# A hybrid decoder step on 8 cores: conditioning matmuls of 512 columns, and decode values with two heads' queries per matmul

**Trace summary.** How to read it: one execution, slowest core, us unless ns; L and a number is a source line. 1 busy time by engine, 2 the same in 40 slices (tenths; PEclk the granted TensorE clock), 3 DMA queues, 4 the chain that set the end, 5 groups by cost and what they waited for, 6 DMA issues and landing times.

```text
span 357.4 us, 6849 instructions; the slowest of 8 cores (346.1 to 357.4 us)
## 1 busy us (share of the span) xinstructions
PE 318.9 (89%) x2478; PEld 228.5 (64%) x2478; DVE 221.7 (62%) x340; ACT 180.1 (50%) x254; POOL 79.1 (22%) x86
## 2 busy tenths in 40 slices
PE   2777687989999999987989899999999999999992
PEld 0633376748678598866778565665455566667892
DVE  2133683687788587012535452568799778787882
ACT  1512442455375655126526240645687887866741
POOL 1000088001364463540653444000010000000000
PEclk9985599999999999998999989999999999999998
DMA  7999999999998997672565999786999999999911
GB/s 175 312 318 359 323 302 337 268 332 333 316 326 281 306 325 280 210 174 108 143 214 164 286 309 259 281 300 211 313 316 341 333 339 339 344 336 350 381 44 33
DMA packets 18580, 98.45 MB, mean 275 GB/s; under 512 B 3735, under 2 KB 3996, under 8 KB 9076
## 3 DMA queue, kind: packets, MB, share of 16 engines
q1 hardware_dynamic: 12708, 79.98, 68.2%
q0 software_dynamic: 5840, 18.04, 16.8%
HBM read 96.87 MB, written 1.14 MB: 274 GB/s over the span
## 4 chain that ended last, share of the span: by engine, by line
PE 57%; DMA 14%; DVE 8%; issue 7%; ACT 5%; another core or an unknown queue 4%; SPq 1%; POOL 1%; DVEq 0%; ACTq 0%; POOLq 0%
PE bank L643 21%; DMA ring<-in_weights 11%; PE bank L625 9%; PE bank L624 9%; PE bank L569 4%; DMA pages<-in_pages_k,idx 3%; DVE ring_r L409 3%; PE bank L785 2%; ACT arena L966 2%; PE bank L665 2%; PE bank L603 1%; ACT high_r L396 1%; DVE arena_r L409 1%; PE bank L740 1%
## 5 line engine op out<-in xcount | busy, mean ns | idle before, releaser
L624 PE MATMUL bank<-arena_r,high_r 128*128 128x260 f32 x224 | 61.6, 296 | 2.0 <-DVE ring_r L377 1.6
L625 PE MATMUL bank<-arena_r,high_r 128*128 128x260 f32 x224 | 59.2, 286 | 1.4 <-issue 1.4
L538 POOL DMA_INDIRECT pages<-in_pages_k,idx x32 | 37.0, 1156 | 90.6 <-PE bank L785 49.8
L643 PE MATMUL bank<-ring_r,arena_r 128*72 128x512 f32 (+2 forms) x148 | 51.9, 351 | 0.0
L643 PE MATMUL bank<-high_r,arena_r 128*72 128x512 f32 (+2 forms) x184 | 50.1, 360 | 0.1
L624 PEld LDWEIGHTS bank<-arena_r,high_r 128*128 128x128 f32 x224 | 43.0, 192 | 9.3 <-issue 9.3
L966 ACT ACTIVATE arena<-bank 128x512 f32<-128x512 f32 (+7 forms) x55 | 24.2, 481 | 44.1 <-remote 13.8
L625 PEld LDWEIGHTS bank<-arena_r,high_r 128*128 128x128 f32 x224 | 42.9, 192 | 1.0 <-issue 1.0
L538 POOL DMA_INDIRECT pages<-in_pages_v,idx x32 | 32.6, 1019 | 45.3 <-PE bank L665 34.2
L966 ACT ACTIVATE arena<-arena 128x523 f32<-128x523 f32 (+6 forms) x41 | 23.5, 590 | 31.1 <-DVE arena L1553 11.3
L643 PE MATMUL bank<-pages_r,arena_r 128*72 128x512 f32 (+1 forms) x136 | 36.3, 355 | 1.0 <-DVE arena_r L409 0.5
(11 more groups left out here) (263 smaller groups left out, 552.2 us busy)
## 6 DMA issues: line engine op xcount, KB each, us to landing
ring<-in_weights SPq DMA_DIRECT2D x56, 1024.0 KB
arena<-in_weights SPq DMA_DIRECT2D x13, 1024.0 KB, 16.4
vtk<-in_weights SPq DMA_DIRECT2D x3, 1024.0 KB
arena<-in_x_feat SPq DMA_DIRECT2D x2, 1040.0 KB, 8.8
arena<-in_gains SPq DMA_DIRECT2D x2, 288.0 KB
pages<-in_pages_k,idx POOLq DMA_INDIRECT x32
pages<-in_pages_v,idx POOLq DMA_INDIRECT x32
near<-bias_table POOLq DMA_DIRECT2D x2, 192.0 KB, 14.1
```

The lines of the kernel that those rows point to most:

```text
L538: pool.indirect_dma_start(pages[:, g % 2, q * TP:(q + 1) * TP], None, src, bass.IndirectOffsetOnAxis(idx[:, page:page + 1], 0)).then_inc(l ...
L624: mm(b0[0:m, 0:HF], w_[:, f, c0:c0 + m], x[:, f, 0:HF], start=st, stop=en)
L625: ins = mm(b1[0:m, 0:HF], w_[:, f, c0:c0 + m], x[:, f, HF:T], start=st, stop=en)
L643: ins = mm(out, x_[:, f, m0:m0 + m], w_[:, j, :], start=start and j == 0 and k == 0, stop=stop and j == len(fs) - 1 and k == 2)
```

**Old kernel.**

- median of 3 runs: 361.63 us
- the three: 372.56, 354.85, 361.63 us
- profiled execution: 358.92 us, span 357.4 us on its slowest core (others from 346.1 us)
- TensorE (PE) busy: 318.9 us, 89% of the span, mean granted clock 0.958
- weight loads (PEld): 228.5 us, 64%
- VectorE (DVE) / ScalarE (ACT) / GpSimd (POOL): 221.7 / 180.1 / 79.1 us
- HBM read: 96.87 MB, 274 GB/s over the span
- chain that ended last: PE 57%, DMA 14%, DVE 8%, issue 7%, ACT 5%

**Task.**

```python
def _modulation(c, w, b):
    m = (jax.nn.silu(c) @ w + b)[:, None, :]
    return jnp.split(m, 6, axis=-1)
...
def _diff_combine(o, lam, subln_g, lam_init):
    d = o[..., 0, :] - lam * o[..., 1, :]
    d = d * lax.rsqrt(jnp.mean(d * d, axis=-1, keepdims=True) + EPS) * subln_g.astype(F32)
...
    def page_step(carry, xs):
        phys, p_idx = xs
        kp = cache_k[layer, phys]
        vp = cache_v[layer, phys]
        k_pos = p_idx * PAGE_SIZE + jnp.arange(PAGE_SIZE)
        s = jnp.einsum('bqhjd,bkhjd->bhjqk', qf, kp.astype(F32)) * scale
        s = s + _rel_bias(rel_table, q_pos, k_pos)[:, None]
        return _online_step(carry, s, vp), None
...
    o = acc / l[..., None]
```

**Patch.** The 24 ada slots now hold 512 rows of w by 512 columns instead of 1024 rows by 256, so that a slot is 4 matmuls of 512 columns, one in each row band; the bytes are the same. The decode values now take two matmuls a page instead of four: 32 factor columns are the 16 live ones of two heads, against the 256 value columns of both, and even and odd pages go to different halves of bank 6's rows. Half of each 32 x 256 result (one head's factors with the other's values) is not used. The copy out of bank 7 drops the zero columns, and pT is half as large. Since the rows of bank 6 are now in another order, the reciprocals are permuted by one more matmul ("turn_d", one column, through bank 7) before dsel is built from them; it is put between turn_vs and att_v on TensorE. The constants grow by a 128 x 128 permutation, o_sb is 256 wide, and modbc has three rows of D instead of four.

```diff
...
-K_HOT8, K_IOTA, K_N = 502, 518, 519
+K_HOT8, K_IOTA, K_PERM, K_N = 502, 518, 519, 647
...
-    ("val", 4), ("turn_vs", 0), ("att_v", 0), ("seg", 0), ("pvt", 5), ("state", 0), ("val", 5), ("y", 0), ("pvt", 6), ("gmod", 0), ("att_t", 2),
+    ("val", 4), ("turn_vs", 0), ("turn_d", 0), ("att_v", 0), ("seg", 0), ("pvt", 5), ("state", 0), ("val", 5), ("y", 0), ("pvt", 6), ("gmod", 0), ("att_t", 2),
...
-    ("tok", 1), ("tok", 2), ("tok", 3), ("tok", 4), ("turn_vs", 0), ("seg", 0), ("att_w", 3), ("decay", 0), ("state", 0), ("gate", 0), ("ssd", 0),
+    ("tok", 1), ("tok", 2), ("tok", 3), ("tok", 4), ("turn_vs", 0), ("turn_d", 0), ("seg", 0), ("att_w", 3), ("decay", 0), ("state", 0), ("gate", 0), ("ssd", 0),
...
-        return [("w_ada", 0, n * IT, IT)]
+        return [("w_ada", n % 2 * D // 2, n // 2 * 2 * IT, 2 * IT)]
...
-        pT = at(A_XP + 3104, 2, IP * P)
+        pT = at(A_XP + 3104, 2, IP * 64)
...
-        modbc = sb("modbc", [OWN, 4, D])
+        modbc = sb("modbc", [OWN, 3, D])
...
-        dsel, o_sb = sb("dsel", [P, H * DT]), sb("o_sb", [P, VD])
+        dsel, o_sb = sb("dsel", [P, H * DT]), sb("o_sb", [P, 2 * VD])
...
-                w = slot(n).rearrange("p (k c) -> p k c", k=KT)
-                cols = slice(j % 2 * IT, (j % 2 + 1) * IT)
-                for f in range(KT):
-                    r = 32 * (f % 4)
-                    ins = mm(bank[r:r + 2, cols], cT[:, 2 * f:2 * f + 2], w[:, f, :], start=(f < 4 and not (biased and j % 2)),
-                             stop=(f >= 4 and not biased))
+                w = slot(n).rearrange("p (k c) -> p k c", k=4)
+                for q in range(4):
+                    f = 4 * (j % 2) + q
+                    ins = mm(bank[32 * q:32 * q + 2, :], cT[:, 2 * f:2 * f + 2], w[:, q, :], start=j % 2 == 0, stop=j % 2 == 1 and not biased)
...
-                    for h in range(H):
-                        m = P if g < GROUPS else DT
-                        v_ = pages[:, g % 2, q * TP + h * VD:q * TP + (h + 1) * VD] if g < GROUPS else vs[:, h * VD:(h + 1) * VD]
-                        p_ = pT[:, g % 2, q * P + 32 * h:q * P + 32 * h + 32] if g < GROUPS else o_sb[0:DT, 32 * h:32 * h + 32]
-                        ins = mm(bk[6][32 * h:32 * h + 32, 0:VD], p_, v_, start=(g == 0 and q == 0), stop=(g == GROUPS - 1 and q == IP - 1))
+                    for k in range(2):
+                        r, cols = 64 * (q % 2) + 32 * k, slice(2 * k * VD, 2 * (k + 1) * VD)
+                        v_ = pages[:, g % 2, q * TP + cols.start:q * TP + cols.stop] if g < GROUPS else vs[:, cols]
+                        p_ = pT[:, g % 2, q * 64 + 32 * k:q * 64 + 32 * k + 32] if g < GROUPS else o_sb[0:DT, 32 * k:32 * k + 32]
+                        ins = mm(bk[6][r:r + 32, 0:2 * VD], p_, v_, start=(g == 0 and q < 2), stop=(g == GROUPS - 1 and q >= 2))
...
+                elif kind == "turn_d":
+                    pe.wait_ge(S("o_sb"), 1)
+                    b = turn_bank(item)
+                    mm(b[:, 0:1], cst[:, K_PERM:K_PERM + P], small[:, M_DR:M_DR + 1], start=True, stop=True).then_inc(S("turn_ps"), 1)
...
+                    turned(pe, ("turn_d", 0))
-                        ins = mm(bk[3][OWNP:OWN, h * VD:(h + 1) * VD], dsel[:, h * DT:(h + 1) * DT], o_sb[:, :], start=True, stop=True)
+                        ins = mm(bk[3][OWNP:OWN, h * VD:(h + 1) * VD], dsel[:, h * DT:(h + 1) * DT],
+                                 o_sb[:, h % 2 * VD:(h % 2 + 1) * VD], start=True, stop=True)
...
-                    if n < GROUPS:
-                        A(pT[:, n % 2, :], bk[7][:, :], ACT.Copy).then_inc(S("turn_sb"), 1)
-                    else:
-                        A(o_sb[0:DT, :], bk[7][0:DT, 0:P], ACT.Copy).then_inc(S("turn_sb"), 1)
+                    out, rows_ = (pT[:, n % 2, :], bk[7][:, :]) if n < GROUPS else (o_sb[0:DT, 0:64], bk[7][0:DT, 0:P])
+                    A(out.rearrange("p (g c) -> p g c", c=16), rows_.rearrange("p (g c) -> p g c", c=32)[:, :, 0:16], ACT.Copy)\
+                        .then_inc(S("turn_sb"), 1)
...
-                    A(modbc[:, 3, n * TP:(n + 1) * TP], bk[6 + n][0:OWN, :], ACT.Copy).then_inc(S("mod_sb"), 1)
+                    A(modbc[:, 0, n * TP:(n + 1) * TP], bk[6 + n][0:OWN, :], ACT.Copy).then_inc(S("mod_sb"), 1)
...
-                    L(v.tensor_tensor(small[:, M_DR:M_DR + 1], small[:, M_DR:M_DR + 1], small[:, M_DC:M_DC + 1], ALU.mult))
-                    v.tensor_scalar(dsel[:, :], cst[:, K_DSEL:K_DSEL + H * DT], small[:, M_DR:M_DR + 1], None, ALU.mult).then_inc(S("o_sb"), 1)
+                    v.tensor_tensor(small[:, M_DR:M_DR + 1], small[:, M_DR:M_DR + 1], small[:, M_DC:M_DC + 1], ALU.mult)\
+                        .then_inc(S("o_sb"), 1)
+                elif kind == "turn_d":
+                    L(v.tensor_copy(small[:, M_DR + 1:M_DR + 2], bk[7][:, 0:1]))
+                    v.tensor_scalar(dsel[:, :], cst[:, K_DSEL:K_DSEL + H * DT], small[:, M_DR + 1:M_DR + 2], None, ALU.mult)\
+                        .then_inc(S("turn_sb"), 1)
-                    v.tensor_copy(o_sb[:, :], bk[6][:, 0:VD]).then_inc(S("o_sb"), 1)
+                    v.tensor_copy(o_sb[:, :], bk[6][:, 0:2 * VD]).then_inc(S("o_sb"), 1)
...
-                    add_rows(bk[(4, 0, 1)[c]], cols.start, cols.stop - cols.start, 3).then_inc(S("x_last"), 1)
+                    add_rows(bk[(4, 0, 1)[c]], cols.start, cols.stop - cols.start, 0).then_inc(S("x_last"), 1)
...
-    live = r[r % 32 < 2 * DT]
-    c[live, K_DSEL + live // 32 * DT + DT - 1 - live % DT] = 1
+    head = r % 64 // 16
+    c[r, K_DSEL + head * DT + DT - 1 - r % DT] = 1
+    c[32 * head + r % 16, K_PERM + r] = 1
```

**Forecast.** The prediction took TensorE, 89% busy, to bound the kernel where the change acts. Its terms summed to +0.2 us, no change; with the profiled execution at 358.92 us and the median's spread in view, it forecast 359.5 us, range 353 to 366.5.

**Outcome.** Run time went up by 0.69%.

The changed kernel is slightly slower: its median is 359.88 us against 357.69 us (12 runs each), the ratio of the runs 1.0069, 95% interval 1.0035 to 1.0103, so about 2.5 us. (Some executions of a kernel fall into a slower state of the chip; every ratio here leaves them out, so it differs a little from the quotient of the medians.) "Within 2%" and the forecast of 359.5 us held, but the change of +0.2 us that the sum gave did not: the measured one is clear of zero.

A forecast was written before the change was run, and what follows sets the result against it.

The forecast's parts named there:

- Within 2%: Whole kernel: the forecast outcome of a time less than 2% from before, given a chance of 0.86.
- the sum: All terms of the change added: -0.5 -0.3 -0.3 +1.0 +0.3 = +0.2 us, read as no change.
- The form of the matmuls: Ada and value groups on TensorE: time goes by columns, so ada gains 0 to 1 us, 8 value groups 0.3 us.
- The wait at the new turn: TensorE at turn_d, behind turn_vs: 0.8 us until the copy is done, about 0.2 for the turn, counted as 1.0 us.
- What is won or lost ahead of them reaches the end: Ahead of the last layers' 18.46 us wait for weights: gains or losses reach the end, but are not enlarged.
- The small gains: Ada slots, value groups and the copy out of bank 7: -0.5, -0.3 and -0.3 us.
- -0.5 us for ada: The 24 ada slots on TensorE: between 0 and 1 us saved in all, entered as -0.5 us.
- -0.6 for values and their copies: 8 value groups in wider matmuls, -0.3 us, and the smaller copy out of bank 7, -0.3 us.
- +0.3 for the wider copy and the constants: The wider copy of o_sb and the larger constants: an estimated 0.3 us added.
- The rival: New turn delays later turns, value pages and slot transfers; one more 9 us wait, 370 us; chance of slower 0.05.

**Why the prediction was wrong.**

The main cause of the measured outcome (ratio 1.0069, about 2.5 us slower) is where the new one-column turn stands, right behind the turn of the new tokens' values (turn_vs): TensorE waits there 1.52 us for VectorE to copy turn_vs out of bank 7, and on most cores its clock halves behind the wait. With this turn alone moved to a place where bank 7 is free, the changed kernel measured 0.9967 of the time before; with this wait alone put into the kernel before, that one measured 1.0061. "The stage" below runs from the first matmul of turn_vs to the last of the state matmuls.

1. **The form of the matmuls: right.** The prediction said that TensorE pays by the column, so that half as many matmuls of twice the columns give back nothing on TensorE. Two slots of the conditioning matmuls (ada) took 1.83 us after and 1.84 before, a value group 1.00 and 1.01. The Trainium skill, "TensorE: Matmul & The Clock Gate", section "Back-to-back issue gap", puts the gap of an isolated matmul at full clock at its columns over the clock plus 2.5 ns. By that, halving their number saves little; the trace agrees, with 0.01 us on two slots. For a long stream of weight loads and matmuls the same section gives 81 ns at 128 columns and 131 ns at 512, by which wide matmuls would be cheaper by the column; the trace does not bear this out, with 1.01 us for 32 records of 128 columns and 1.00 us for 8 of 512.

2. **The wait at the new turn: the step that failed, first by its size.** The prediction had TensorE stand at the new turn until the copy of turn_vs is done, and gave that 0.8 us and, with the turn itself, 1.0 us. It measured 1.52 us on every core, and 1.9 us with the turn. The 0.8 was read off the slowest core of the kernel before, where TensorE finished turn_vs at 208.64 us and the copy, already waiting for it, ended at 209.42. But that core had a granted clock of 0.50 from 204.8 to 208.2 us, so TensorE came late to the turn and VectorE stood ready. The windows of that core (window, its length, busy time of PE, PEld, DVE, ACT and POOL, granted clock, DMA share, GB/s):

```profile
204.00:206.00 2.00, 1.94 (x12) 1.51 (x12) 1.09 (x2) 1.56 (x4) 0.00 (x0) 0.70 0.95 305
206.00:208.00 2.00, 2.00 (x34) 1.48 (x34) 1.79 (x3) 1.81 (x3) 0.09 (x1) 0.50 0.99 305
208.00:210.00 2.00, 2.00 (x14) 1.38 (x13) 0.77 (x2) 0.86 (x1) 1.73 (x2) 0.94 1.10 324
```

On core 0, at full clock, turn_vs ended at 202.22 and the copy, held up behind VectorE's multiplications for the last token tile, ended at 203.59: 1.37 us later. That is the wait that the change laid bare, and in the trace of before it stood on this second core.

3. **The clock: left out altogether, the second part of the step that failed.** The prediction priced a wait at its own length. In the changed kernel the granted clock fell to 0.50 behind it on 7 of 8 cores, for 5.1 us of the stage in the mean; in the kernel before it was low there on one core, for 0.3 us. The stage grew from 7.6 us to 9.5 on the core whose clock stayed, and to 11.65 in the mean: 1.9 us for wait and turn, 2.1 for the clock. This term was as large as the wait itself.

4. **"What is won or lost ahead of them reaches the end": wrong for most cores, right for the slowest.** Of the 4.0 us lost in the stage a core got back 2.4 in the mean on its way to the end (143.3 us before, 140.9 after). The slowest core, another one in each of the two executions, got back nothing that shows: 141.7 us from the stage to the end before, 141.8 after.

5. **The small gains: not contradicted, and perhaps undersized.** The prediction had -0.5 us for ada, -0.6 for values and their copies, and +0.3 for the wider copy and the constants; of these, the copy out of bank 7 went from 0.60 to 0.38 us, as it said. The value part without the wait measured 0.9965 (0.9929 to 1.0000), about -1.3 us, and the 512-column ada slots alone 0.9925 (0.9883 to 0.9968), about -2.7 us. But both together, with the turn late, measured 0.9967 (0.9923 to 1.0012), so the two do not add up, and the ada slots alone took TensorE as long as before. What shortened that kernel, and how much of it is real, stays open; no trace shows where it lies. The +0.3 was measured by no run alone.

6. **The rival** (one more wait of 9 us behind the turn, 370 us) did not come: behind the stage, TensorE's waits of over 0.15 us went from 3.6 to 2.3 us a core.

So the sum came out near zero because it set small gains against a wait that was half as long as it really was and had no term for the clock. With 1.9 for 1.0, the clock's 2.1 added and the 2.4 that come back taken off, the sum of +0.2 us becomes +0.8, and the means over the cores of the two profiled executions, 351.2 and 352.0 us, differ by as much, though single executions would not have to agree so closely. The time counts the slowest core, and there the loss was larger (2.5 us). In the two profiled executions the slowest core's stage went from 7.7 to 12.5 us and none of it came back; it reached the stage 1.5 us sooner (206.4 against 207.9), which leaves the 3.3 us between their spans (357.4 and 360.7). Why it came sooner is not shown, and single executions scatter by as much.

That the forecast of 359.5 us lies near the measured 359.88 is luck: it was built on one execution of the kernel before, of 358.92 us, which lay 1.2 above that kernel's median of 12 runs, and on a change of +0.2 us that left out 0.9 us of waiting and 2.1 us of clock.

**What to carry to other kernels.**

Before putting a small step into a shared chain (here, bank 7 with one copy behind each turn), find when the engine that empties the bank will get to it, on a core that runs undisturbed, and put the step where the bank has long been free: 20 us later the same matmul had no wait, and the loss was gone. Do not count on a loss coming back later: in these traces it did on most cores, and not on the slowest one, which sets the time. Price a wait of TensorE by the wait and by the clock behind it. And fewer matmuls of the same total columns are no gain on TensorE by themselves.

**What the runs showed of the hardware.**

- A single wait of 1.51 us, added where TensorE had been busy 4.00 of 4.00 us (core 0 before, 200 to 204 us), brought the granted clock to 0.50 between turn_vs and the last state matmul on 5 of 8 cores, where it was low on one before, for 0.3 us; each microsecond at the low clock cost about 0.4 us. Which cores it hits differs: at the same wait, the state matmuls took 4.28 us on one core and 7.96 on another.
- fp32 matmuls in four row bands of PSUM took, at the full clock, nearly the same time at 128, 256 and 512 columns a matmul for the same total: 1.01 us for 32 records, 0.97 to 1.00 for 16, and 0.97 to 1.00 for 8.
